# Gate columns of prompt tiles 0 and 1 made inside their mix, not in the projection

### Which function is being tuned?

```python
h = modulate(x, norm1_g, sh1, sc1)
z = h @ w_in                     # 1024 x 7168: q, k, v, u and v of the gMLP, two branch gates
q, k = rope(rms_norm(zq)), rope(rms_norm(zk))
o = attend(q, k, v, lam)         # differential attention; the sample reads 2048 cached positions
a_out = rms_norm(o, subln_g) * (1 - lambda_init)
s_out = u * (tril(W_s) @ rms_norm(v) + b)          # u, v = gelu(zuv)
mix = (sigmoid(ga) * (a_out @ w_att_out) + sigmoid(gb) * (s_out @ w_gm_out)) @ w_out
x = x + g1 * mix
h2 = modulate(x, norm2_g, sh2, sc2)
x = x + g2 * peer(h2, ...)       # 8 heads, top 16 of 128 x 128 experts: 128 rows of u and of v per token
```

### What does the change do?

Tiles 0 and 1 join the tiles whose gate columns are made in the mix: their h rows are stored, mix 0 gets the 14 extra steps (EARLY_STEPS) and 16 extra weight loads, and the eight gate blocks of the projection hold one unit each, the sample's. The sample's attention is spread over the lengthened stretch.

```diff
-LATE_GATES = (2, 3, 4, 5, 6, 7)
-FRONT_GATES = (0, 1, 8)
+LATE_GATES = (0, 1, 2, 3, 4, 5, 6, 7)
+FRONT_GATES = (8,)
...
-                    if t - 1 in LATE_GATES:
-                        sp.wait_ge(s_h, t)
-                        sp.dma_start(late_rows(g.h1, t - 1), h[:, (t - 1) % 2, :]).then_inc(s_hst[(t - 1) % 2], 16)
+                    for d in (0, 1) if t == 2 else (t - 1,):
+                        sp.wait_ge(s_h, d + 1)
+                        sp.dma_start(late_rows(g.h1, d), h[:, d % 2, :]).then_inc(s_hst[d % 2], 16)
...
-FUSED = (1, 2, 3)
+FUSED = (0, 1, 2, 3)
...
-    MIXED = att_steps(0) + 33
+    MIXED = att_steps(0) + EARLY_STEPS + 33
...
-                    if (kind, k) == ("mix", 33):
+                    if (kind, k) == ("mix", EARLY_STEPS + 33):
```

### What does the profiler show before the change?

How to read it: one execution, slowest core, us unless ns; L and a number is a source line. 1 busy time by engine, 2 the same in 40 slices (tenths; PEclk the granted TensorE clock), 3 DMA queues, 4 the chain that set the end, 5 groups by cost and what they waited for, 6 DMA issues and landing times.

```text
span 4320.4 us, 47441 instructions
## 1 busy us (share of the span) xinstructions
PE 2864.8 (66%) x16977; PEld 1791.7 (41%) x16977; DVE 2477.1 (57%) x5662; ACT 632.6 (15%) x1258; POOL 2418.4 (56%) x2485
## 2 busy tenths in 40 slices
PE   6999888698884767758876676757444455333354
PEld 4767555477774434426544354525111122000010
DVE  3558354213878499957644584675466467567411
ACT  3223343101211134411101011000000000000000
POOL 1000034321554677767667676676776677777675
PEclk8999989798897888979888788878566656665656
DMA  6543499985997999999999999999999999999999
GB/s 248 203 165 127 135 360 364 378 331 200 383 386 277 415 397 369 360 414 421 421 414 420 420 409 407 420 418 419 392 409 399 400 415 413 411 420 420 363 417 355
DMA packets 459142, 1565.22 MB, mean 362 GB/s; under 512 B 50486, under 2 KB 99863, under 8 KB 436860
## 3 DMA queue, kind: packets, MB, share of 16 engines
q0 software_dynamic: 351376, 1271.99, 74.3%
q1 hardware_dynamic: 104652, 269.22, 16.3%
q10 hardware_dynamic: 2880, 20.97, 1.3%
HBM read 1514.97 MB, written 47.14 MB: 362 GB/s over the span
## 4 chain that ended last, share of the span: by engine, by line
POOL 29%; DMA 20%; PE 17%; issue 12%; DVE 9%; POOLq 1%; ACT 1%; SPq 0%; DVEq 0%; ACTq 0%
DMA v_rows<-in_peer_v,expertsT 14%; POOL u_rows L1028 13%; POOL v_rows L1041 12%; PE ps_bank L1225 6%; PE ps_y L1395 5%; POOL v_rows_extra L1041 3%; DVE u_rows L2119 3%; DMA u_rows<-in_peer_u,experts 3%; DMA v_rows<-in_cache_v 2%; PE ps_bank L1231 2%; DMA v_rows_extra<-in_peer_v,expertsT 1%; DVE neg_max L1662 1%; PE ps_y L1353 1%; PE ps_bank L1144 0%; PE ps_y L1331 0%
## 5 line engine op out<-in xcount | busy, mean ns | idle before, releaser
L2119 DVE CUSTOM_DVE_ANT_0 u_rows<-u_rows,h_rows 128x1024 f32<-128x1024 f32 x1056 | 1292.3, 1225 | 1111.5 <-DMA u_rows<-in_peer_u,experts 939.0
L1028 POOL DMA_INDIRECT u_rows<-in_peer_u,experts x1024 | 1086.6, 1061 | 463.0 <-issue 286.6
L1395 PE MATMUL ps_y<-v_rows,w_columns 128*32 128x512 f32 x3552 | 660.6, 880 | 923.5 <-DMA v_rows<-in_peer_v,expertsT 882.4
L1041 POOL DMA_INDIRECT v_rows<-in_peer_v,expertsT x888 | 941.1, 1060 | 493.0 <-PE ps_y L1395 249.0
L1395 PEld LDWEIGHTS ps_y<-v_rows,w_columns 128*32 128x32 f32 x3552 | 133.4, 139 | 1308.2 <-issue 1305.4
L1225 PE MATMUL ps_bank<-weights,turned_a 128*128 128x256 f32 (+1 forms) x2688 | 614.6, 389 | 16.9 <-DVE u_then_b L1763 8.5
L1225 PEld LDWEIGHTS ps_bank<-weights,turned_a 128*128 128x128 f32 (+1 forms) x2688 | 509.0, 191 | 155.6 <-issue 77.3
L1231 PE MATMUL ps_bank<-turned_a,weights 128*128 128x256 f32 (+1 forms) x1280 | 271.4, 372 | 0.9 <-ACT turned_a L1419 0.9
L1395 PE MATMUL ps_y<-v_rows_extra,w_columns 128*32 128x512 f32 x672 | 144.1, 1005 | 188.1 <-DMA v_rows_extra<-in_peer_v,expertsT 187.3
L237 POOL DMA_DIRECT2D w_in_buf<-in_w_in x13 | 11.6, 891 | 440.3 <-DVE w_in_low L416 440.3
L1231 PEld LDWEIGHTS ps_bank<-turned_a,weights 128*128 128x128 f32 x1280 | 233.0, 202 | 59.4 <-issue 33.7
(11 more groups left out here) (288 smaller groups left out, 3547.3 us busy)
## 6 DMA issues: line engine op xcount, KB each, us to landing
u_rows<-in_cache_kT POOLq DMA_DIRECT2D x128, 512.0 KB, 6.4
v_rows<-in_cache_v POOLq DMA_DIRECT2D x128, 512.0 KB, 6.3
weights<-in_w_gates SPq DMA_DIRECT2D x48, 1024.0 KB, 8.3
weights<-in_peer_w_q SPq DMA_DIRECT2D x40, 1024.0 KB, 7.7
w_in_buf<-in_w_in POOLq DMA_DIRECT2D x14, 2048.0 KB, 8.9
weights<-in_w_att_out SPq DMA_DIRECT2D x20, 1024.0 KB, 8.2
weights<-in_w_gm_out SPq DMA_DIRECT2D x20, 1024.0 KB, 8.2
weights<-in_w_out SPq DMA_DIRECT2D x20, 1024.0 KB, 8.2
```

The lines of the kernel that those rows point to most:

```text
L1028: pool.indirect_dma_start(ur[:, slot, :], None, g.peer_u, bass.IndirectOffsetOnAxis(ap=col, axis=0)).then_inc(s_ur[slot], 16)
L1041: pool.indirect_dma_start((vx if other else vr)[:, slot, :], None, g.peer_v, bass.IndirectOffsetOnAxis(ap=idxT[:, t % 3, k:k + 1], axis=0) ...
L1395: last = nc.tensor.matmul(ps_y[32 * j:32 * (j + 1), b:b + CB], wcol[:, base:base + 32], (vx if four[j][0] else vr)[:, four[j][1], b:b + CB ...
L2119: nc.vector.tensor_tensor_reduce(ur[:, slot, :], ur[:, slot, :], hrow[:, t % 2, :], 1.0, 0.0, ALU.mult, ALU.add, a[:, s:s + 1]).then_inc(s ...
```

### What were the times without the change?

| what | before |
|---|---|
| median of 3 runs | 4336.41 us (4332.21 to 4340.12) |
| span of the profiled execution | 4320.4 us |
| PE busy | 2864.8 us (66%) |
| DVE busy | 2477.1 us (57%) |
| POOL busy | 2418.4 us (56%) |
| ACT busy | 632.6 us (15%) |
| HBM read, written | 1514.97 MB, 47.14 MB |
| first expert row fetched at (timeline) | 1080.38 us |

### Faster or slower?

The kernel now needs 2.3% more time.

The changed kernel took 4438.44 us (median of 4 runs, 4416.85 to 4440.61), the kernel before 4336.0 us beside it: the ratio is 1.0227, with a 95% interval of 1.0203 to 1.0251. It is 102 us slower. The forecast was 4359 us, in a range of 4338 to 4384.

What follows compares the result with a forecast made beforehand. The prediction held the projection's short blocks bound equally by TensorE and the weight chain, and the tail by matmuls and weight traffic before the first expert row: 4336 - 22 + 45 = 4359 us, range 4338 to 4384.

Steps and rivals of the forecast that it cites:

- the term for the matmuls of the tail: Tail, before the first expert row: gate columns of tiles 0 and 1 cost 256 matmuls, 57 us of TensorE.
- The discount for overlap: Tail: matmul and traffic costs not added whole, as some sample traffic moves earlier; between 35 and 60 us, 45 taken.
- 35 of traffic: Tail: 16 MB of added weights less about 3 MB of rows no longer read, 13 MB, some 35 us at 375 GB/s.
- the spread over 86 steps instead of 72: Tail: spreading the sample's attention further moves some traffic from the first part to the second, so limits are not added whole.
- the mechanism: Projection's last blocks: load, rounding copy and subtraction keep 17 us a block, though 87 us of TensorE work is removed.
- its terms, 11 + 5 + 5: Projection saving, taken as 22 us: very last block 11 us shorter, two gate blocks between full ones some 5 us each.
- the two gate blocks that stand between full ones: Projection: they release the next weights only about 14 us after they begin, so give some 5 us each.
- The strongest way to the other side: Short projection blocks fall to about 15 us (35 off), matmuls fill idle time at 750 to 800, tail +25: 4326 us; faster 0.12.

### Why was the prediction wrong?

**The main cause.** The change adds 512 matmul records, about 115 us of TensorE, ahead of the first expert row (FRONT is the part of the tail up to that row), and TensorE's list there is the path: FRONT grew by 105.2 us and TensorE's busy time in it by 111.1. The first expert row moved from 1080.38 to 1181.03 us. The kernel before with nothing but 512 matmul records added took 4443.6 us, 102.2 us more than the kernel before, and the change as a whole cost 102.4. The changed kernel with seven eighths of its added matmuls left out lost only 45.5. The projection, which was to pay for part of it, came out 4.6 us shorter, with 16 units (87 us of TensorE) less in it; 22 were forecast.

**The direction was right, the term for the matmuls of the tail was half of what it is: this is the step that failed.** The prediction took 256 matmuls and 57 us for the gate columns of two tiles, from one row of the trace that read "x256" in 57.22 us. The count of 16 blocks x 2 tiles x 8 row blocks from the source is 256 too, which agrees with the row by chance. In the trace each of these fp32 matmuls stands as two records: a block of 16 matmuls in the source is 32 records and 7.1 us, and the row held eight of the 16 blocks; adding 256 such matmuls to the source of the kernel before added 512 records. The group of TensorE's weight products in this part grew from 256 records and 57.5 us to 768 and 174.1 us. That is 116.6 us where the sum had 57, and the missing 59.6 us, added whole, would have taken the forecast of 4359 to 4419, within 20 us of the measured 4438. The Trainium skill, in "FP8 and Floating Point Precision", section "TensorE Precision Notes", gives for a matmul in true FP32 "4 passes through PE array". The trace fits: its two records for one such matmul of 256 columns take 0.446 us together (2 x 0.223), where one record of a rounded matmul of 512 columns takes 0.23 us in the projection, so that a column costs 3.9 times as much. A count of one block's records against its source would have done as well.

**The discount for overlap was taken off the wrong cost.** The prediction took 45 us from 57 of matmuls and 35 of traffic, on the ground that neither limit is added whole. Of the traffic that held: with TensorE's work in place, 11.4 MB less of gate weights changed the time by about 10 us (+92 instead of +102 to the kernel before), no more than the runs scatter. TensorE's work was added nearly whole: 111.1 us of busy time, 105.2 us of FRONT. It did fill waits, but those that the change itself made: with seven eighths of the added matmuls left out TensorE was idle 145.6 us in FRONT, in the changed kernel 105.3, and in the kernel before 111.1.

Why the waits of the kernel before stayed is not shown. 75.4 us of them are for value pages of the sample's attention. In the changed kernel TensorE waited 0.7 us for pages in the 154 us from its first added matmul at 776.52 to 930, but 34.8 us ahead of them and 32.3 us behind them. So the waits stood elsewhere in the list, which is worked in order. In the kernel before with the matmuls alone added, 93.4 of the 111.1 us of idle time already lay ahead of the added work, which then could not fill it. With the sample's attention spread over 72 steps as before, the waits for pages did fall to 48.2 us, but the same matmuls took 12 us longer and the first expert row came no earlier. The program lets GpSimd fetch only six value pages ahead and fills a slot again when TensorE has used it, which would keep the waits; that is argued from the source and was not tried.

**The traffic was a real limit, but one that hid behind the other.** With the products of mix 0 cut to an eighth, the loss fell from 102 to 45.5 us and not to nothing: the DMA engines then ran 1.00 to 1.02 busy at up to 414 GB/s from 750 to 900 us. With the loads cut as well it fell to 15 us. So matmuls and loads are worth 57 and 31 us in this order, and loads and matmuls 10 and 77 in the other: the two costs overlap, and neither has a price of its own. What the last 15 us are was not taken apart; an eighth of the products (about 14 us of TensorE) and the 14 added steps are still in that kernel.

**How the sample's attention is spread did not matter.** The prediction based part of its discount on the spread over 86 steps instead of 72. With the spread put back to 72 the kernel took 4428.1 us, within the scatter of the changed one, and the first expert row came at 1181.22 us instead of 1181.03.

**The projection: the mechanism was right, the saving too large by 17 us.** The prediction said that the short blocks are held at 17 us each by load, rounding copy and subtraction, whether they have three units or one. They are: the last five rounding copies span 68.2 us both before and after, 17 us apart, and TensorE waited 68.6 us for weights in the changed projection. The prediction took 22 us off (its terms, 11 + 5 + 5, add up to 21) and the trace shows 4.6. Three things took the rest. First, the two gate blocks that stand between full ones were to give 5 us each and gave nothing. The rounding copies that follow one such block and its neighbour start at 309.18 and 379.40 us before, 70.2 us apart, and at 312.53 and 384.48 after, 72.0 us apart, although 11 us of TensorE's work are gone between them. The copies of the blocks that follow a gate block started at 293.43 and 365.62 us, when its single unit was just done; with the subtraction they took 8 us, and TensorE waited 8.9 and 11.2 us for them (0.9 us in one such wait before) and then ran 13 or 14 matmuls 0.43 us apart instead of 0.23:

```profile
301.55 0.79 PE L275 MATMUL ps_z<-w_in_high,hT_high 128*128 128x512 f32 x1 [8.93 <-DVE w_in_low L416]
...
373.73 0.79 PE L275 MATMUL ps_z<-w_in_high,hT_high 128*128 128x512 f32 x1 [11.15 <-DVE w_in_low L416]
```

Second, the projection began late: the load of the third block's weights was issued at 118.50 us instead of 114.82. Third, and least, the last block gave 9.8 us and not 11 (from its rounding copy to the tail 18.9 us, against 28.7 before). It too started slowly behind its wait. The changed kernel's windows of the last blocks, with the granted clock third from the end:

```profile
480.00:500.00 20.00, 9.72 (x36) 3.97 (x34) 4.42 (x1) 5.95 (x4) 0.88 (x1) 0.74 0.47 172
500.00:520.00 20.00, 7.21 (x24) 2.99 (x24) 4.42 (x1) 4.33 (x3) 0.00 (x1) 0.73 0.03 9
```

In the kernel before the granted clock is 1.00 from 480 to 520 us, the 2.4 GHz level. In these last blocks the first third of a unit behind a wait now runs at the slow rate: the last unit, with the clock at 0.73 on average, took from 509.27 to about 516.3 us, 7.0 us where 24 matmuls at 0.23 take 5.5. The late start is not explained: with the units put back and the h rows stored as in the change, that load came at 115.69. With all 16 units put back in the changed kernel its tail began at 528.84 us instead of 520.00, and it took 4432.8 us (+100.0 to the kernel before), so 87 us of TensorE's work were worth 9 us or so at the end of the projection, 2.5 us at the first expert row, and nothing in the total that the runs can tell. This kernel's tail began 4.2 us later than that of the kernel before, with the same units; which part of that is the stores of two more tiles of h was not taken apart.

**The strongest way to the other side did not come.** It had the weight loads of the short blocks speed up to 15 us a block (they stayed near 17), and the added matmuls fill TensorE's idle time from 750 to 800 us. There the busy time rose from 28.86 to 35.13 us of 50, and from 28.18 to 49.25 in the next 50, but over the whole of FRONT the idle time fell by 5.8 us only.

### What carries over to other kernels?

Work is worth moving out of a stretch only if its engine is what the stretch waits for once the work is gone; here three units of TensorE and the chain of load, rounding copy and subtraction both took 17 us a block, so two units less saved nothing in the short blocks. Check the cost of one block against its source, records and all, before multiplying: a count that agrees by chance can be half of the work. And idle time inside a list that an engine works in order is not by itself a reserve for added work: ask where in the list the waits stand. Here 111 us of idle time became 105 when 115 us of matmuls were added, and in the kernel before 93 of them lay ahead of its first weight product. Adding the work alone to the old kernel gives its price in one run, but only for the place where it is added.

### What was not expected of the hardware?

In these traces the granted clock of TensorE fell behind waits of about 10 us. In the last blocks of the projection before, almost without waits, it was 1.00, the 2.4 GHz level; after, with such waits between units of 24 matmuls, it was 0.67 to 0.74 on average (windows of 20 us); with the 16 units put back in the changed kernel it was 1.00 again from 480 to 520 us. Behind a wait of 9.76 us the first eight matmuls were 0.43 us apart, the others 0.23; 0.43 against 0.23 is near the ratio of the levels of 1.2 and 2.4 GHz. In the last unit that cost some 1.5 us; between the short blocks it cost nothing, because TensorE had to wait for the next weights anyway. "TensorE: Matmul & The Clock Gate" of the Trainium skill, section "HAM oscillation — how this bites in real kernels", tells of the same thing in a kernel that waits for data between short bursts of matmuls.
